# Folding two left-over tokens' sums on VectorE and TensorE, with list and DMA turns at other places

**Profiler page.** How to read it: one execution, slowest core, us unless ns; L and a number is a source line. 1 busy time by engine, 2 the same in 40 slices (tenths; PEclk the granted TensorE clock), 3 DMA queues, 4 the chain that set the end, 5 groups by cost and what they waited for, 6 DMA issues and landing times.

```text
span 2429.2 us, 49981 instructions
## 1 busy us (share of the span) xinstructions
PE 2348.4 (97%) x17098; PEld 2189.0 (90%) x17098; DVE 1987.0 (82%) x2991; ACT 1322.8 (54%) x2318; POOL 973.1 (40%) x1103
## 2 busy tenths in 40 slices
PE   8958999999999999999999999999999999999996
PEld 7947989898998989899998989899998989899996
DVE  5667797979788797979889797979889797979865
ACT  5754555555546555555545555555545555555564
POOL 0003525354362535355362635345352645445111
PEclk9978999999999999999999999999999999999998
DMA  7764558586766758586666868586666858576694
GB/s 240 216 197 133 180 157 259 173 246 193 207 199 188 245 155 251 181 242 190 196 206 183 247 170 242 175 240 205 187 199 181 249 171 248 185 230 196 196 348 156
DMA packets 409171, 501.85 MB, mean 207 GB/s; under 512 B 86477, under 2 KB 358357, under 8 KB 409138
## 3 DMA queue, kind: packets, MB, share of 16 engines
q1 hardware_dynamic: 381730, 449.56, 60.1%
q0 software_dynamic: 23232, 36.67, 6.6%
q10 hardware_dynamic: 4176, 15.21, 1.6%
HBM read 443.27 MB, written 46.31 MB: 202 GB/s over the span
## 4 chain that ended last, share of the span: by engine, by line
PE 43%; DVE 18%; issue 14%; DMA 6%; SPq 4%; POOL 4%; ACT 2%; DVEq 1%; POOLq 0%; ACTq 0%
PE bank L1602 43%; DVE acc_left L1444 8%; DVE w_lo L1413 5%; DMA x_rows<-u_rows,idx 4%; SPq L666 4%; POOL planes L784 2%; DMA x_rows<-planes 2%; DVE x_lo L1423 1%; ACT w_hi L977 1%; POOL carrier L705 1%; DVE hid_lo L1511 1%; DVE hid L1496 1%; ACT planes L1016 1%; ACT marks_a L955 0%; DVEq L1443 0%
## 5 line engine op out<-in xcount | busy, mean ns | idle before, releaser
L1602 PE MATMUL bank<-x_lo,w_hi 128*128 128x260 f32 (+1 forms) x4096 | 1163.9, 284 | 10.8 <-DVE x_lo L1418 9.7
L1602 PE MATMUL bank<-x_hi,w_lo 128*128 128x258 f32 x4096 | 1150.9, 281 | 0.0
L1602 PE MATMUL bank<-x_hi,w_hi 128*128 128x256 f32 (+1 forms) x4096 | 1145.2, 280 | 0.0
L1602 PEld LDWEIGHTS bank<-x_lo,w_hi 128*128 128x128 f32 x4096 | 772.7, 189 | 29.5 <-issue 28.3
L1413 DVE TENSOR_TENSOR w_lo<-raw,w_hi 128x1024 fp32r<-128x1024 f32 x584 | 726.1, 1243 | 85.9 <-ACT w_hi L977 81.4
L1602 PEld LDWEIGHTS bank<-x_hi,w_hi 128*128 128x128 f32 x4096 | 778.5, 190 | 0.8 <-issue 0.8
L1602 PEld LDWEIGHTS bank<-x_hi,w_lo 128*128 128x128 f32 x4096 | 769.2, 188 | 0.0
L977 ACT ACTIVATE w_hi<-raw 128x1024 fp32r<-128x1024 f32 x581 | 608.6, 1050 | 203.2 <-PE bank L1602 184.3
L705 POOL TENSOR_TENSOR carrier<-carrier 128x1 f32<-128x1 f32 x390 | 152.7, 391 | 1015.7 <-ACT y_rows L1041 430.6
L1444 DVE SCALAR_TENSOR_TENSOR acc_left<-raw,hid_left,acc_left 128x1024 f32<-128x1024 f32 x330 | 433.3, 1313 | 0.0
L750 POOL DMA_INDIRECT list_rows<-pair_now,slot_now x285 | 375.7, 1318 | 93.6 <-issue 86.7
(11 more groups left out here) (220 smaller groups left out, 2296.2 us busy)
## 6 DMA issues: line engine op xcount, KB each, us to landing
raw<-in_moe_w_down SPq DMA_DIRECT2D x98, 1024.0 KB, 5.2
raw<-in_moe_w_gate SPq DMA_DIRECT2D x97, 1024.0 KB, 5.9
raw<-in_moe_w_up SPq DMA_DIRECT2D x97, 1024.0 KB, 9.1
raw_more<-in_moe_w_gate SPq DMA_DIRECT2D x31, 1024.0 KB
raw_more<-in_moe_w_up SPq DMA_DIRECT2D x31, 1024.0 KB
raw_more<-in_moe_w_down SPq DMA_DIRECT2D x30, 1024.0 KB
h_in<-in_x SPq DMA_DIRECT2D x18, 512.0 KB, 5.7
h_acc<-h_mid SPq DMA_DIRECT2D x17, 448.0 KB, 4.9
```

What stands on the lines that cost most here:

```text
L1602: return nc.tensor.matmul(dst, lhs, rhs, start=start, stop=stop)
```

**Old kernel.**

| what | value |
|---|---|
| median time | 2431.91 us |
| profiled execution, its own time | 2431.1 us |
| its span in the trace | 2429.2 us |
| TensorE matmul busy | 2348.4 us (97%) |
| VectorE busy | 1987.0 us (82%) |
| ScalarE busy | 1322.8 us (54%) |
| GpSimd busy | 973.1 us (40%) |
| VectorE split of a 128x1024 quarter, L1413 | 584 of `raw`, 1243 ns each |
| VectorE `add_left`, L1444 | 330, 1313 ns each |
| HBM | 202 GB/s over the span |

**Computes.**

```python
def _expert_choice_ffn(u, router_w, w_gate, w_up, w_down):
    B, T, D = u.shape                              # 1, 2064, 1024
    cap = CAPACITY_FACTOR * T // N_EXPERTS         # 258
    aff = jax.nn.softmax(jnp.einsum('btd,de->bte', u, router_w), axis=-1)
    g, idx = lax.top_k(jnp.swapaxes(aff, 1, 2), cap)
    flat_idx = idx.reshape(B, N_EXPERTS * cap)
    xs = jax.vmap(lambda ub, ib: ub[ib])(u, flat_idx).reshape(B, N_EXPERTS, cap, D)
    hid = jax.nn.silu(jnp.einsum('becd,edf->becf', xs, w_gate)) * \
        jnp.einsum('becd,edf->becf', xs, w_up)
    ys = jnp.einsum('becf,efd->becd', hid, w_down) * g[..., None]
    return jax.vmap(lambda yb, ib: jnp.zeros((T, D), u.dtype).at[ib].add(yb))(
        ys.reshape(B, N_EXPERTS * cap, D), flat_idx)

# after it: h = h + _expert_choice_ffn(_rmsnorm(h, norm_ffn), ...); h = _rmsnorm(h, norm_final)
```

**Change tried.**

- The fold of an expert's two sums is split. At the end of the next block 0, VectorE turns each `acc_left[:, t]` in 32x32 blocks into `x_rows`, and in block 1 it sums each block along its rows (`left_r`, 128x64). TensorE adds the four groups of partitions by one matmul with `same_lane` (`fold_lanes`) ahead of quarter 5 of block 1.
- ScalarE copies the 64x32 result out, and GpSimd, after piece 11 of the list, sends it to HBM, reads it back as two rows, multiplies by the gates and scatters (`scatter_left`). The old fold stays for the last turn of the loop alone, behind the loop.
- The list's pieces go two quarters earlier, and `next_list` moves from step 4 to step 1 of block 3.
- The four DMA transposes are issued behind the last down load, not behind the next expert's first load.
- ScalarE's joins start at row 4 of down, not at 5; the small part of x is turned after row 9, not 10, and its rest made at row 12, not 14.

The diff, cut to its core:

```diff
-        CARRIES = NT + 7
+        CARRIES = NT + 9
+        JOIN_STEPS = {4: ((0, 0),), 5: ((0, 1),), 6: ((0, 2), (1, 0)), 7: ((1, 1),), 8: ((1, 2), (2, 0)),
+                      9: ((2, 1),), 10: ((2, 2), (3, 0)), 11: ((3, 1), (KD // 2, 2)), 12: ((3, 2),)}
+        REST_STEPS = {7: 0, 9: 1, 11: 2, 13: 3}
...
# SyncE
-                    else:
-                        down_rows(n, m)
+                        continue
+                    if m == 23:
+                        sp.wait_ge(x_planed, 4 * n + 4)
+                    down_rows(n, m)
+                    if m == 23:
+                        for b in range(2):
+                            for h in range(2):
+                                sp.dma_start_transpose(x_cols[:, h, :, b * P:(b + 1) * P], planes[:, b, h, :])\
+                                  .then_inc(x_crossed, 16)
...
# GpSimd
+            def scatter_left(n):
+
+                pool.wait_ge(lanes_out, n + 1)
+                carry(n)
+                pool.dma_start(lane_rows, left_out[0:LEFT * QUAD, :]).then_inc(left_moved, 16)
+                pool.wait_ge(left_moved, 32 * n + 16)
+                carry(n)
+                pool.dma_start(y_two[0:LEFT, :], lane_rows.rearrange("(t i) j -> t (i j)", t=LEFT))\
+                    .then_inc(left_moved, 16)
+                pool.wait_ge(left_moved, 32 * n + 32)
+                carry(n)
+                nc.gpsimd.tensor_tensor(y_two[0:LEFT], y_two[0:LEFT],
+                                        gates_now[0:LEFT, 2:3].broadcast_to([LEFT, D]), ALU.mult)\
+                  .then_inc(left_scaled, 1)
+                pool.wait_ge(left_scaled, n + 1)
+                pool.wait_ge(scattered, 32 * n)
+                carry(n)
+                pool.indirect_dma_start(h_acc, bass.IndirectOffsetOnAxis(ap=idx_now[0:LEFT, 2:3], axis=0),
+                                        y_two[0:LEFT, :], None, bounds_check=T - 1, oob_is_err=False,
+                                        compute_op=ALU.add).then_inc(left_scattered, 16)
...
                 for c in range(NT):
-                    pool.wait_ge(quarters, QE * n + c + 6)
+                    pool.wait_ge(quarters, QE * n + c + 4)
...
+                    if c == 11:
+                        scatter_left(n)
...
# ScalarE
+                    if lanes and q == 6:
+                        act.wait_ge(lanes_folded, n + 1)
+                        act.wait_ge(left_moved, 32 * n)
+                        nc.scalar.activation(left_out[0:LEFT * QUAD], bank[0:LEFT * QUAD, 4, 0:QUAD], ACT.Copy)\
+                          .then_inc(lanes_out, 1)
...
-                act.wait_ge(folded, n + 1)
-                act.wait_ge(quad_set, 4 * LEFT * (n + 1) + 3)
-                nc.scalar.activation(y_quad[:], bank[:, 4, :], ACT.Copy, scale=gate_quad[:, 0:1]).then_inc(quad_done, 1)
+            act.wait_ge(folded, 1)
+            act.wait_ge(quad_set, 4 * LEFT + 3)
+            nc.scalar.activation(y_quad[:], bank[:, 4, :], ACT.Copy, scale=gate_quad[:, 0:1]).then_inc(quad_done, 1)
...
# VectorE
+            def turn_sums(n, t):
+
+                dve.wait_ge(x_joined, 8 * n + 8)
+                dve.wait_ge(left_done, 32 * n + 31 + t)
+                nc.vector.transpose(x_rows[:, t, :], acc_left[:, t, :]).then_inc(left_turned, 1)
+
+            def reduce_sums(n, t):
+
+                dve.wait_ge(left_turned, LEFT * n)
+                dve.wait_ge(lanes_folded, n)
+                nc.vector.tensor_reduce(left_r[:, t * QUAD:(t + 1) * QUAD],
+                                        x_rows[:, t, :].rearrange("p (b r) -> p b r", r=QUAD), AX.X, ALU.add)\
+                  .then_inc(left_reduced, 1)
...
                     if left_of is not None:
                         add_left(left_of, 48 + q)
+                        if q >= 6:
+                            turn_sums(left_of, q - 6)
+                    if reduce_at is not None and q < LEFT:
+                        reduce_sums(n, q)
...
-                    gate_up(n, b, list_at=4 if b == 3 else None)
+                    gate_up(n, b, list_at=1 if b == 3 else None, reduce_at=0 if b == 1 else None)
...
-                    if k == 14:
-                        rest_of_x(KD // 2, XT * n + 2 * XT)
+                    if k in REST_STEPS:
+                        rest_of_joined(n, REST_STEPS[k])
+                    if k == 12:
+                        rest_of_x(KD // 2, XT * n + 2 * XT - 1)
...
# TensorE
+            def fold_lanes(n):
+
+                pe.wait_ge(left_reduced, LEFT * n + LEFT)
+                pe.wait_ge(y_rows_done, 4 * n)
+                mm(bank[0:LEFT * QUAD, 4, 0:QUAD], left_r[:], same_lane[:], True, True).then_inc(lanes_folded, 1)
...
+                    if lanes and q == 5:
+                        fold_lanes(n)
...
-                    if k == 10:
+                    if k == 9:
                         turn_left(n)
                 pe.wait_ge(x_lo_done, XT * n + 2 * XT)
                 pe.wait_ge(x_again, n + 2)
                 gate_up(n + 1, 0)
-                fold_left(n)
+            fold_left(NE - 2)
```

More of the change, by code:

```diff
@@ L78, in constant_columns @@
                     ("slots", PICKED), ("reset", NE * NT), ("valid", NT), ("valid_m1", NT),
-                    ("tok_hi", NT), ("tok_lo", NT), ("chunk", 1), ("quad", 2 * LEFT), ("fold", NE), ("far", 1), ("tok", NT), ("search", 2 * (ROUNDS + 1))):
+                    ("tok_hi", NT), ("tok_lo", NT), ("chunk", 1), ("quad", 2 * LEFT), ("fold", NE), ("far", 1), ("tok", NT), ("search", 2 * (ROUNDS + 1)),
+                    ("same_lane", QUAD)):
         cols[name] = (at, at + n)
@@ L128, in constants @@
     put("far", FAR + k)
+    put("same_lane", (k % QUAD)[:, None] == np.arange(QUAD)[None, :])
     rank = k // NE
@@ L158, in encoder_kernel @@
     list_rows = nc.dram_tensor("list_rows", [CAP, 2], i32, kind="Internal").ap()
+    lane_rows = nc.dram_tensor("lane_rows", [LEFT * QUAD, QUAD], f32, kind="Internal").ap()
     x2 = x[0]
@@ L196, in encoder_kernel @@
         chunk_quad = sb("chunk_quad", [P, 1 + 2 * LEFT], f32)
+        same_lane = sb("same_lane", [P, QUAD], f32)
         chunk = chunk_quad[:, 0:1]
@@ L287, in encoder_kernel @@
         left_up = sb("left_up", [P, 2, LEFT], f32)
+        left_r = sb("left_r", [P, LEFT * QUAD], f32)
+        left_out = sb("left_out", [P, QUAD], f32)
         all_but_last = ExitStack()
@@ L378, in x_whole @@
             return planes.rearrange("p b h d -> p (b h d)").bitcast(f32).rearrange("p (k t) -> p k t", k=KD)                [:, 2 * i:2 * i + 2]
+        y_two = planes[:, 0].rearrange("p h d -> p (h d)").bitcast(f32)
         def two_banks(b):
@@ L477, in encoder_kernel @@
         left_done = sem("left_done")
+        left_ready = sem("left_ready")
+        left_turned = sem("left_turned")
+        left_reduced = sem("left_reduced")
+        lanes_folded = sem("lanes_folded")
+        lanes_out = sem("lanes_out")
+        left_moved = sem("left_moved")
+        left_scaled = sem("left_scaled")
+        left_scattered = sem("left_scattered")
         folded = sem("folded")
@@ L502, in encoder_kernel @@
         block = ctx.enter_context(nc.Block())
-        SMALL = 8
+        SMALL = 9
         LIST_BANKS = (6, 7, 4)
@@ L575, in _ @@
                 sp.dma_start(far[:], consts[:, cols["far"][0]:cols["far"][1]]).then_inc(loaded_c, 16)
+            with nc.allow_non_contiguous_dma(reason="a few columns"):
+                sp.dma_start(same_lane[:], consts[:, cols["same_lane"][0]:cols["same_lane"][1]]).then_inc(loaded_c, 16)
             sp.dma_start(reset[:], consts[:, cols["reset"][0]:cols["reset"][1]]).then_inc(loaded_c, 16)
@@ L659, in _ @@
                         sp.wait_ge(left_done, 32 * n + 2 * k + 2)
-                    if m == 0:
-                        sp.wait_ge(x_planed, 4 * n + 4)
                     gate_up_piece(n + 1, m)
[L663 to L667, removed]
             for m in range(SLOTS, 24):
@@ L735, in _, with carry @@
                     src = rest[:]
+            carried = [0]
+            def carry(n):
+                pool.wait_ge(carrier_set, CARRIES * n + 1 + carried[0])
+                carried[0] += 1
+                carry_wait()
+            def scatter_left(n):
[17 more added lines that the diff above has]
+                                        compute_op=ALU.add).then_inc(left_scattered, 16)
             def send_list(n):
@@ L746, in send_list @@
                 for c in range(NT):
-                    pool.wait_ge(quarters, QE * n + c + 6)
-                    pool.wait_ge(carrier_set, CARRIES * n + 1 + c)
-                    carry_wait()
+                    pool.wait_ge(quarters, QE * n + c + 4)
+                    carry(n)
                     pool.indirect_dma_start(list_rows, bass.IndirectOffsetOnAxis(ap=slot_now[:, c:c + 1], axis=0),
@@ L752, in send_list @@
                         .then_inc(list_sent, 16)
+                    if c == 11:
+                        scatter_left(n)
```

(99 more changed lines are left out.)

**Effect.** Slower: a run takes 7.8% more time than it did.

The changed kernel takes 2622.95 us (median of 4 runs, 2620.99 to 2624.84) against 2432.02 us of the kernel before: 1.0784 times as long, 95% interval 1.0767 to 1.0801. It is slower by 191 us, 12.7 us for each of fifteen turns of the loop over experts.

A forecast was written before the change was run, and what follows sets the result against it. The prediction took TensorE, busy for 97% of the span, to set the pace: 15.1 us of folds plus 9.7 us of waiting saved, less 4.5 us added, gives 20.3 us, or 2412 us, with a range of 2405 to 2428.

The forecast's parts named there:

- one small matmul: On TensorE, added for each of fifteen experts: put at 0.3 us with its change of operands, 4.5 us in all.
- the way to a slower kernel that I named: List lands late, VectorE waits, weight splits come late; TensorE loses 2 us per expert, 2441 us; slower by over 0.2%: 0.12.
- should pay for: On GpSimd: the list's earlier start should pay for two transfers, a product and a scatter put between its pieces.
- the list's lead in quarters: On GpSimd and VectorE: the list is asked for three quarters earlier, about 8.5 us; its start also comes earlier.
- The terms of my sum: TensorE's savings of 15.1 us and 9.7 us, less 4.5 us added, giving 20.3 us.
- Fourteen folds of 1.08 us: On TensorE between two blocks: fourteen of fifteen folds of the left-over tokens' sums go, saving 15.1 us.
- the wait for x_lo: TensorE's wait for the last piece of x_lo, made two rows earlier, was to vanish: 9.7 us in fifteen turns.
- VectorE's two turns and two sums: On VectorE, 128x1024 each, about 5 us per expert: expected to be absorbed where it waits for ScalarE.
- the 20.3 us that I forecast to save: Whole kernel: 15.1 + 9.7 - 4.5 us saved on TensorE, giving 2412 us.

**Why the prediction was wrong.**

I forecast 2412 us, faster; it took 2622.95 us. Two causes, each shown by a run, make the kernel slower: the longer body of TensorE's loop over experts, and a list of tokens that VectorE gets some 9 us too late in each expert. With the first undone (block 1 back in the inner loop) the kernel took 2514.51 us, with the second undone (the list read at step 4 of block 3 again) 2493.10 us, and with both undone 2427.36 us.

The first was not in the prediction at all. It listed as TensorE's only addition one small matmul, and passed over the edit that lets this matmul stand in block 1 alone, which the diff, cut to its core, does not show either:

```diff
-                with pe.Fori(1, 4) as b:
+                gate_up(n, 1, lanes=True)
+                with pe.Fori(2, 4) as b:
                     gate_up(n, b)
```

Block 1 is unrolled ahead of an inner loop over blocks 2 and 3. This makes the body of the loop over experts longer by 192 matmuls, and then instructions are loaded anew in each turn: 145 packets in the span in place of 18, which is 8.5 more in each of fifteen turns. In the turn read from the trace TensorE stands 3.6 us at the loop's start, then runs at the lower clock. Unrolling block 1 in the kernel before, with nothing else changed, cost 89 us (2433.63 to 2522.93 us); of the 95 us between the two traces' spans 65 us are idle time of TensorE and 30 us longer busy time. Undoing it in the changed kernel gave 108 us back (2622.95 to 2514.51 us).

The Trainium skill ("Runtime: NRT & Kernel Launch", section "Instruction fetch mechanics") says that a taken branch to a target outside the current two pages of instructions has to fetch it before execution goes on. The trace agrees for the longer body: TensorE is idle right behind the loop's branch, and one packet falls in that gap (1277.8 to 1281.17 us). The kernel before, whose loops branch back as well, loads nothing on this queue between 400 and 2300 us. The changed kernel loads 2.09 MB more than it, 139 KB per turn; at which length a body stops being kept, no run shows.

The second was the way to a slower kernel that I named, at a chance of 0.12 for slower, and priced too low: the list lands late, and the weight splits behind it come late. The prediction said that the list's earlier start "should pay for" the scatter put between its pieces. It did not: the pieces are let go two quarters earlier, but VectorE reads the list three quarters earlier, so the start did not even pay for that. And two transfers of 8 KB through HBM, each waited for, take 9.2 us (1306.92 to 1316.09), and with the product and the scatter 18.2 us pass between two pieces of the list. In the kernel before the last piece went 14.0 us ahead of VectorE's being ready for the list; now it went 2.4 us ahead. The list landed 10 us after VectorE wanted it (9.0 us in the mean of fifteen), and VectorE, which works in order, split no weights meanwhile. With block 1 back in TensorE's inner loop, so that this cause stands alone, the kernel took 2514.51 us, 81 us above the kernel before; leaving out the two transfers in it brought 2417.34 us. The mechanism was right, and its size was off: I put it at 2 us of TensorE's time per expert, and it was 5.8 us, as reading the list at step 4 again in that kernel gave 87 us back (2514.51 to 2427.36 us). I had counted the list's lead in quarters but had put no time on the transfers, though the kernel before shows 2.88 us of idle time on GpSimd for the landing of a list's last piece.

The terms of my sum came out near their sizes, though the sum did not come out whole. The small matmul takes 0.32 us, as the timeline of the changed kernel shows, where I had put 0.3:

```profile
1297.49 0.28 PE L1682 MATMUL bank<-x_hi,w_lo 128*128 128x258 f32 x1
1297.70 0.30 PE L1682 MATMUL bank<-same_lane,left_r 128*64 128x32 f32 x2
1297.93 0.39 PE L1682 MATMUL bank<-x_lo,w_hi 128*128 128x260 f32 x1
```

Fourteen folds of 1.08 us went, and the wait for x_lo, 9.7 us, went. VectorE's two turns and two sums (1.24 and 1.22 us each) made no wait of note: with block 1 back in the inner loop and the list read at step 4 again, TensorE waited 2.6 us for splits in the whole span. That kernel took 2427.36 us, faster than before by 0.25% (0.14 to 0.35%). It has three small matmuls per expert where one is needed; without the other two it would be at about 2427.4 - 15 x 2 x 0.32 = 2418 us, an estimate that was not run. So of the 20.3 us that I forecast to save, 6 us were measured, and about 16 us would be by this estimate; where the rest went no run shows. The two causes laid 196 us on top (2427.36 to 2622.95 us).

The two causes together cost more than one by one. Against the 2427.36 us of the kernel with neither, the late list alone costs 87 us (2514.51) and the long body alone 66 us (2493.10), 153 us in sum, and both at once 196 us (2622.95). Why 43 us come on top is open; the wait for the list is longer with both (135.4 us against 111.6 us), and both send TensorE to the lower clock (a mean of 0.972 with the late list alone, 0.976 with the long body alone, 0.956 with both, 0.985 with neither), but no run separates these.

**What to carry to other kernels.**

Before an inner loop is unrolled, or split to let one instruction stand in one of its turns, count what it does to the length of the body around it, and look at the line on instruction loads: a body that stayed loaded and now no longer does cost 6.0 us in each turn here (89 us in fifteen), with the same matmuls in the same order. A round trip through memory that is waited for, put in the middle of a queue, delays all that stands behind it there; price it by landings in the trace and compare it with the slack of the engine that reads the result in order. Where a wait's releaser could not have been what the instruction needs, the name in the bracket is only the last event ahead of it.

**What the runs showed of the hardware.**

A loop body of TensorE can stay loaded over all turns (no instruction packet between 400 and 2300 us in the kernel before) or instructions be loaded anew in each (about 8.5 packets of 16 KB per turn), and an edit of 192 matmuls lies between the two. A gap of 3.6 us without matmuls was followed by a granted clock of 0.50, the level of 1.2 GHz, from 1282.17 to 1285.40 us, so products started 0.215 us apart, not 0.12, and the gap cost 1.4 us more than its length.
